# Loads and copies in another order, turns of four entries in the first tile, and two heads routed singly

### Which function is being tuned?

```python
def peer(x, w_pq, subkeys, pu, pv):
    qp = (x @ w_pq).reshape(T, PEER_HEADS, 2, D_PKEY // 2)
    s = jnp.einsum('thcd,hcnd->thcn', qp, subkeys).astype(f32)
    s1, i1 = lax.top_k(s[:, :, 0], PEER_TOPK)
    s2, i2 = lax.top_k(s[:, :, 1], PEER_TOPK)
    cand = (s1[..., :, None] + s2[..., None, :]).reshape(T, PEER_HEADS, PEER_TOPK * PEER_TOPK)
    cidx = (i1[..., :, None] * N_KEYS + i2[..., None, :]).reshape(T, PEER_HEADS, PEER_TOPK * PEER_TOPK)
    top_s, sel = lax.top_k(cand, PEER_TOPK)
    eidx = jnp.take_along_axis(cidx, sel, axis=-1)
    g = jax.nn.softmax(top_s, axis=-1)
    u = pu[eidx]
    vv = pv[eidx]
    a = jax.nn.gelu(jnp.einsum('thkd,td->thk', u, x).astype(f32))
    return jnp.einsum('thk,thkd->td', (g * a).astype(vv.dtype), vv).astype(x.dtype)
```

### Which lines change?

The store of the bias table to scratch moves behind seven groups of loads on SyncE's queue. ScalarE copies the second chunk of the streams' queries ahead of the first gate's exponential, and TensorE makes the third and fourth chunks of the streams' queries before the first round. The first tile's rounds are cut into halves of four entries, and each piece of the prompt's work stands in a half of its own. Heads 0 and 1 of the streams are routed one after the other, and the routing of experts is cut into two pieces. Two pieces more of the last tile's routing come after the first tile (`LATE`).

```diff
-LATE = 6
+LATE = 8
-PARTS = [(2, 0, 2, 0), (2, 2, 2, 2), (2, 4, 4, 4), (0, 4, 4, 0), (0, 0, 4, 4), (1, 4, 4, 0), (1, 0, 4, 4)]
+PARTS = [(2, 0, 1, 0), (2, 1, 1, 1), (2, 2, 2, 2), (2, 4, 4, 4), (0, 4, 4, 0), (0, 0, 4, 4), (1, 4, 4, 0), (1, 0, 4, 4)]
...
 def query_steps():
-    steps = [[("qs", 3), ("sc", 2, 3)], [("y", a, 0), ("y", a, 1)], [("y", b, 0), ("y", b, 1)],
-             [("hnT", t, i) for t in (a, b) for i in range(2)] + [("qq", 8)],
-             [("qq", 9), ("qq", 10)], [("qq", 11), ("qq", 12), ("sc", a, 2)], [("qq", 13), ("qq", 14)],
...
+    steps = [[("y", a, 0)], [], [("y", a, 1)], [("sc", 2, 2)], [("y", b, 0)], [("sc", 2, 3)], [("y", b, 1)], [],
+             turns[:2], turns[2:]]
+    steps += [[("qq", i)] for i in (8, 9, 10, 11)]
+    steps += [[("qq", 12), ("sc", a, 2)]] + [[("qq", i)] for i in (13, 14, 15)]
...
+    return steps + [[]] * (2 * ROUNDS - len(steps))
...
             load_w(wbuf["W0"], w_in_of["iq"], "iq")
-            was_read(sp, "bvec")
-            sp.dma_start(d["scratch"][:, :, 0:511], over(bvec, 1, P)).then_inc(bvec_out, 16)
             load_w(wbuf["W1"], w_in_of["ak"], "ak")
...
             load_w(wbuf["W3"], w_in_of["av"], "av")
+            was_read(sp, "bvec")
+            sp.dma_start(d["scratch"][:, :, 0:511], over(bvec, 1, P)).then_inc(bvec_out, 16)
             sp.wait_ge(bvec_out, 16)
...
             heads_turned(1)
+            stream_queries(1)
             gate_exp(0)
-            stream_queries(1)
             gate_exp(1)
             stream_queries(2)
+            stream_queries(3)
...
             stream_queries(2)
-            scores(2, 2)
-            for i in range(ROUNDS):
+            stream_queries(3)
+            for i in range(2 * ROUNDS):
...
-                weigh(0, i, i == 0, i == ROUNDS - 1)
+                g = i % 2
+                weigh(0, i // 2, i < 2, i // 2 == ROUNDS - 1, 0, range(HALF * g, HALF * g + HALF))
...
-            for i in range(2):
-                route_subkeys(2, i)
-                route_pairs(2, 2 * i, 2)
-                route_experts(i)
+            for e in range(2):
+                route_subkeys(2, 0, (e,))
+                route_pairs(2, e, 1)
+                route_experts(e, 0)
+                route_experts(e, 1)
+            route_subkeys(2, 1)
             steps = routing_steps()
-            for i in range(ROUNDS):
-                dots(0, ORDER[0], i)
+            for i in range(2 * ROUNDS):
+                g = i % 2
+                dots(0, ORDER[0], i // 2, 0, range(HALF * g, HALF * g + HALF))
                 for step in steps[i]:
                     take_step(*step)
```

More of the change, by code:

```diff
@@ L123, in psum_plan @@
     add("V", "sc21")
-    add("A", "qs2")
-    add("V", "sc22")
+    add("A", "qs2", "qs3")
     for what, *k in sum(query_steps(), []):
@@ L133, in query_steps @@
     a, b = ORDER[1:]
-    steps = [[("qs", 3), ("sc", 2, 3)], [("y", a, 0), ("y", a, 1)], [("y", b, 0), ("y", b, 1)],
-             [("hnT", t, i) for t in (a, b) for i in range(2)] + [("qq", 8)],
-             [("qq", 9), ("qq", 10)], [("qq", 11), ("qq", 12), ("sc", a, 2)], [("qq", 13), ("qq", 14)],
-             [("qq", 15), ("qq", 4), ("sc", a, 3)], [("qq", 5), ("qq", 6)], [("qq", 7), ("qq", 0), ("sc", a, 1)],
-             [("qq", 1), ("qq", 2)], [("qq", 3), ("sc", a, 0)], [("sc", b, 2), ("sc", b, 3)], [("sc", b, 1)],
-             [("sc", b, 0)]]
@@ L140, in query_steps @@
-    return steps + [[]] * (ROUNDS - len(steps))
+    turns = [("hnT", t, i) for t in (a, b) for i in range(2)]
+    steps = [[("y", a, 0)], [], [("y", a, 1)], [("sc", 2, 2)], [("y", b, 0)], [("sc", 2, 3)], [("y", b, 1)], [],
+             turns[:2], turns[2:]]
+    steps += [[("qq", i)] for i in (8, 9, 10, 11)]
+    steps += [[("qq", 12), ("sc", a, 2)]] + [[("qq", i)] for i in (13, 14, 15)]
+    steps += [[("qq", 4), ("sc", a, 3)]] + [[("qq", i)] for i in (5, 6, 7)]
+    steps += [[("qq", 0), ("sc", a, 1)]] + [[("qq", i)] for i in (1, 2, 3)]
@@ L143, in routing_steps @@
+    steps += [[("sc", a, 0)], [("sc", b, 2)], [("sc", b, 3)], [("sc", b, 1)], [("sc", b, 0)]]
+    return steps + [[]] * (2 * ROUNDS - len(steps))
 def routing_steps():
     a, b = ORDER[1:]
[L146 to L149, removed]
@@ L150, in routing_steps @@
-    late = [[("pairs", b, 4)], [("experts", 5)], [("subkeys", b, 1)], [("subkeys", b, 0)], [("pairs", b, 0)],
-            [("experts", 6)]]
-    assert len(steps) == ROUNDS and len(late) == LATE
+    steps = [[("pairs", 2, 2)], [("experts", 2, 0), ("experts", 2, 1)], [("y", a, 0)], [("y", a, 1)],
+             [("subkeys", 2, 2)], [("y", b, 0)], [("subkeys", 2, 3)], [("y", b, 1), ("norm",)],
+             [("pairs", 2, 4)], [("pairs", 2, 6)], [("experts", 3, 0)], [("experts", 3, 1)], [], [], [],
+             [("subkeys", a, 2)], [], [], [], [("subkeys", a, 3)], [("pairs", a, 4)], [("pairs", a, 6)],
+             [("experts", 4, 0)], [("subkeys", a, 1)], [("experts", 4, 1)], [], [], [("subkeys", a, 0)],
+             [("pairs", a, 0)], [("pairs", a, 2)], [("experts", 5, 0)], [("experts", 5, 1)]]
@@ L153, in routing_steps @@
+    late = [[("subkeys", b, 2)], [("subkeys", b, 3)], [("pairs", b, 4), ("pairs", b, 6)], [("experts", 6, 0), ("experts", 6, 1)],
+            [("subkeys", b, 1)], [("subkeys", b, 0)], [("pairs", b, 0), ("pairs", b, 2)], [("experts", 7, 0), ("experts", 7, 1)]]
+    assert len(steps) == 2 * ROUNDS and len(late) == LATE
     return steps + late
@@ L791, in _, with weights_of @@
             heads_turned(1)
+            stream_queries(1)
             gate_exp(0)
-            stream_queries(1)
             gate_exp(1)
             stream_queries(2)
+            stream_queries(3)
             gflat = gates.rearrange("p t h k -> p t (h k)")
-            def weights_of(done, n, t, e0):
-                for s in range(SLOTS):
+            def weights_of(done, n, t, e0, places=range(SLOTS)):
+                for s in places:
                     count = done + s + 1
@@ L823, in step_exps @@
                 for what, *k in steps[i]:
-                    if what == "experts":
+                    if what == "experts" and k[1] == 0:
                         gate_exp(k[0])
@@ L832, in _ @@
                     for i in range(ROUNDS):
[L833 to L841, removed]
+                        for g in range(2):
+                            for what, *k in query_steps()[2 * i + g]:
+                                if what == "hnT":
+                                    turned(*k)
+                                elif what == "qq":
+                                    read(f"qq{k[0]}", qqT[:, k[0], :], ACT.Copy, bank(f"qq{k[0]}")[:, 0:PROMPT])
+                            weights_of(i * SLOTS, n, t, i * SLOTS, range(HALF * g, HALF * g + HALF))
+                            step_exps(2 * i + g)
                 else:
@@ L847, in _ @@
                             if 2 * i + h < LATE:
-                                step_exps(ROUNDS + 2 * i + h)
+                                step_exps(2 * ROUNDS + 2 * i + h)
                     with act.Fori(late, WROUNDS) as i:
@@ L1190, in prompt_query, with weigh @@
                 end(last)
-            def weigh(n, i, first, final, h=0):
+            def weigh(n, i, first, final, h=0, places=range(SLOTS)):
                 done = (n * ROUNDS + i) * SLOTS if n == 0 else n * HK + i * WIDE + h * SLOTS
-                for s in range(SLOTS):
+                for s in places:
                     pe.wait_ge(diag_ok, done + s + 1)
@@ L1222, in _ @@
                         prompt_query(*k)
-                    elif what == "qs":
-                        stream_queries(*k)
                     elif what == "y":
@@ L1597, in _, with route_subkeys, route_pairs @@
             sv = svals.rearrange("p (h c) k -> p h c k", c=2)
-            def route_subkeys(t, i):
+            def route_subkeys(t, i, heads=(0, 1)):
                 filled(dve, f"sc{t}{i}")
                 b = bank(f"sc{t}{i}")
[L1602 to L1609, removed]
+                q = [2 * e + c for e in heads for c in range(2)]
+                r = [4 * i + c for c in q]
+                last = top16([svals[:, c, :] for c in r], [sidx[:, c, :] for c in r],
+                             [b[:, P * c:P * c + P] for c in q], [sw[:, c, :] for c in q])
+                if heads[-1] == 1:
+                    done(last)
+                else:
+                    link(last)
+            def route_pairs(t, h0, n):
+                if n > 1 or h0 % 2:
+                    was_read(dve, f"sc{t}{(h0 + n - 1) // 2}")
                 for h in range(h0, h0 + n):
@@ L1615, in route_pairs, with route_experts @@
                            [candf[:, h - h0, :] for h in r], [cand2[:, h - h0, :] for h in r]))
-            def route_experts(part):
+            def route_experts(part, c):
                 t, h0, n, pos = PARTS[part]
                 lo, m = PK * h0, PK * n
[L1621 to L1627, removed]
-                g = gates[:, t, pos:pos + n]
```

(49 more changed lines are left out.)

### What did one profiled run look like?

One profiled execution on the slowest core, in us unless ns is written; L12 is line 12 of the kernel. 1 busy time (PEld: TensorE's weight loads), 2 busy tenths in 40 slices (PEclk: granted clock), 3 DMA queues, 4 the chain that ended last, 5 costly groups with the idle time before them and its releaser, 6 DMA issues.

```text
span 1352.2 us, 12839 instructions
## 1 busy us (share of the span) xinstructions
PE 1145.0 (85%) x3320; PEld 557.9 (41%) x3320; DVE 799.5 (59%) x1850; ACT 448.3 (33%) x1346; POOL 691.0 (51%) x898
## 2 busy tenths in 40 slices
PE   6499999997998999999696886988877888888786
PEld 4265666656544555544332332322222222222222
DVE  5135612559755965786979979555555555455544
ACT  2012202220323242433343434443344433343443
POOL 1010000212335546456668865877776777778770
PEclk9799989998899999989887887999998999999999
DMA  6694230417888999999999999999999999999995
GB/s 177 147 340 169 86 141 0 156 55 288 329 346 332 388 398 382 374 359 397 385 426 425 424 425 425 426 427 426 426 425 425 426 426 427 425 426 426 425 427 245
DMA packets 70174, 459.11 MB, mean 340 GB/s; under 512 B 7428, under 2 KB 15976, under 8 KB 18160
## 3 DMA queue, kind: packets, MB, share of 16 engines
q0 software_dynamic: 55296, 402.68, 71.8%
q1 hardware_dynamic: 13984, 55.17, 12.0%
q10 hardware_dynamic: 848, 0.71, 0.2%
HBM read 450.82 MB, written 7.71 MB: 339 GB/s over the span
## 4 chain that ended last, share of the span: by engine, by line
PE 42%; DMA 34%; POOL 8%; DVE 7%; issue 4%; ACT 3%; ACTq 0%; POOLq 0%; SPq 0%; DVEq 0%
DMA arena<-in_peer_uv,arena 30%; PE ps L1200 18%; PE ps L892 6%; PE ps L898 5%; PE ps L1189 4%; DMA arena<-in_w_in 4%; POOL arena L625 3%; PE ps L1112 3%; POOL arena L624 2%; DVE arena L1655 2%; ACT arena L814 1%; POOL arena L618 1%; POOL arena L601 1%; PE ps L1169 1%; PE ps L1044 1%
## 5 line engine op out<-in xcount | busy, mean ns | idle before, releaser
L1200 PE MATMUL ps<-arena 128*128 128x512 f32 x1536 | 743.5, 626 | 155.7 <-ACT arena L814 155.7
L1655 DVE CUSTOM_DVE_ANT_0 arena<-arena 128x1024 f32<-128x1024 f32 x384 | 469.1, 1235 | 359.4 <-DMA arena<-in_peer_uv,arena 358.3
L1200 PEld LDWEIGHTS ps<-arena 128*128 128x128 f32 x1536 | 285.1, 196 | 606.5 <-ACT arena L814 318.4
L625 POOL DMA_INDIRECT arena<-in_peer_uv,arena x256 | 301.7, 1179 | 56.2 <-issue 51.4
L806 ACT ACTIVATE arena<-arena 128x1 f32<-128x1 f32 x384 | 77.0, 200 | 435.3 <-DVE arena L1655 434.5
L814 ACT ACTIVATE arena<-arena 128x128 f32<-128x128 f32 x384 | 154.2, 402 | 20.7
L601 POOL DMA_INDIRECT arena<-in_peer_uv,arena x128 | 142.6, 1114 | 26.9 <-issue 22.4
L892 PE MATMUL ps<-arena 128*128 128x384 f32 (+1 forms) x336 | 114.6, 498 | 18.3 <-DMA arena<-in_w_in 18.1
L676 ACT ACTIVATE arena<-ps 128x512 f32<-128x512 f32 (+2 forms) x63 | 30.5, 510 | 281.6 <-PE ps L1189 98.0
L808 ACT ACTIVATE arena<-arena 128x1 f32 (+1 forms) x384 | 113.0, 294 | 31.4
L624 POOL TENSOR_TENSOR arena<-arena 128x1 f32<-128x1 f32 x256 | 104.1, 407 | 14.1 <-POOL arena L618 8.3
(11 more groups left out here) (234 smaller groups left out, 747.6 us busy)
## 6 DMA issues: line engine op xcount, KB each, us to landing
arena<-in_w_in SPq DMA_DIRECT2D x8, 2048.0 KB, 9.9
arena<-in_w_pq SPq DMA_DIRECT2D x6, 2048.0 KB, 8.2
arena<-in_peer_uv,arena POOLq DMA_INDIRECT x384, 27.2
arena<-in_w_out SPq DMA_DIRECT2D x4, 1024.0 KB, 6.1
arena<-in_state_C SPq DMA_DIRECT2D x1, 2064.0 KB, 7.5
out_new_C_s<-arena SPq DMA_DIRECT2D x1, 2064.0 KB, 6.6
arena<-in_cache_k SPq DMA_DIRECT2D x4, 512.0 KB, 9.9
arena<-in_cache_v SPq DMA_DIRECT2D x1, 2048.0 KB, 8.8
```

Of the source, the lines that this page charges most:

```text
L625: nc.gpsimd.indirect_dma_start(slots[HALF * g + s], None, d["peer_uv"], bass.IndirectOffsetOnAxis(ap=isl[g][:, s:s + 1], axis=0)).then_inc ...
L1200: last = mm(ps[:, BANKS + half, :], diag[:, s, :], slots[SLOTS * h + s][:, DM + 512 * half:DM + 512 * half + 512], start=first and s == 0, ...
L1655: v.tensor_tensor_reduce(slots[k][:, 0:DM], slots[k][:, 0:DM], hn[t], 1.0, 0.0, ALU.mult, ALU.add, aslot[:, s:s + 1]).then_inc(a_ok, 1)
```

### How fast was the old version?

| what | before |
|---|---|
| time, median of 3 runs | 1352.15 us |
| the profiled execution's own time | 1354.05 us |
| its span | 1352.2 us |
| TensorE (PE) busy | 1145.0 us, 85% |
| VectorE (DVE) busy | 799.5 us, 59% |
| GpSimd (POOL) busy | 691.0 us, 51% |
| ScalarE (ACT) busy | 448.3 us, 33% |
| gathered by GpSimd's queue | 402.68 MB |
| HBM read | 450.82 MB |
| chain that ended last | PE 42%, DMA 34%, POOL 8%, DVE 7% |

### What happened to the run time?

Run time went down by 2.4%.

The changed kernel takes 1319.2 us (median of 4 runs, 1317.29 to 1322.73) against 1352.64 us for the kernel before, timed beside it: a ratio of 0.9758, with an interval from 0.9725 to 0.9792. It is faster by 33.4 us.

What follows compares the result with a forecast made beforehand. TensorE was taken to bound the kernel up to the first gather, then the gathers, their queue full at 425 GB/s in later tiles. 1352 - 17 (store) - 7 (first head) - 15 (first tile) = 1313 us, between 1298 and 1330.

Steps and rivals of the forecast that it cites:

- Its frame: Whole kernel: TensorE sets the pace up to the first gather, then the gathers do, with their queue full at 425 GB/s later.
- 17 us for the store: Early TensorE wait of 18.13 us for the second weight load: nearly vanishes, 17 us gained as the store's readers may wait.
- 7 us for the first head: Routing of the streams' first two heads, 15.8 us together: one alone takes about half, first gather some 7 us earlier.
- 15 us net for the first tile: First tile's gather rounds: gain from spread projections less the cost of split queries, taken as 15 us.
- a gain of 15 us by the projections: First tile, 55 us from 353: queue at 308 GB/s loses 15 us; one projection per round brings most back.
- a cost of some 10 us by the queries: Later in the first tile: TensorE waits twice for ScalarE, 1.33 us each, over eight rounds, some 10 us.
- slots that are full by then hide a part: First tile's query rounds: full slots hide part of the some 10 us of added TensorE waits for ScalarE.
- The way to a slower kernel that the prediction named: Late store holds readers 18 us, each of 32 halves waits some 2.7 us: about 1366 us; slower had chance 0.04.

### Why was the prediction right, and which of its sizes were off?

The prediction was 1313 us, between 1298 and 1330, and the time is 1319.2 us. Its frame held in the main: TensorE sets the pace up to the first gather, an earlier gather moves the end, and the later tiles run at 425 GB/s before and after. In the first tile it held only in part: where TensorE makes the prompt's queries between the products with gathered rows, TensorE sets the pace, and not the gathers' queue. The main cause of the outcome is the place of the bias table's store. Before, TensorE stood idle for 18.1 us at 47 us until a weight load behind that store landed. With the store moved alone the kernel took 1330.3 us against 1349.9 us, and with the store put back alone the changed kernel took 1343.5 us. So the store is worth 20 to 24 us of the 33.4, and the rest of the change 8 to 11 us.

Three terms made the sum: 17 us for the store, 7 us for the first head, and 15 us net for the first tile. The last was a gain of 15 us by the projections and a cost of some 10 us by the queries, of which full slots were to hide a part. These two do not give 15 us net, unless all of the cost is hidden or the gain is larger than was said; the forecast took the 15 us without a reason for that.

- **The store, 17 us forecast: too small.** It brought 20 to 24 us. The forecast took off some time for the store's readers, but TensorE waited for none of them: VectorE waited 4.54 us for the store at 81 us, off TensorE's path. And it counted only the idle time. Products of the second weight load that took 7.10 and 6.90 us for 16 on either side of the gap ran as 32 in 10.57 us without it, some 3.4 us less. In the window from 40 to 66 us the clock granted to TensorE was 0.66 in the kernel before, with the gap, and 1.00 in the changed kernel, without one. A second fall of the clock, told below, makes some 3 us more.
- **The first head routed alone, 7 us forecast: right.** With the first two heads routed together again the first gather was issued at 304.77 instead of 297.28 us, and the kernel took 1326.0 us, 6.8 more. Of these 7.5 us, 1.2 were there before the routing, as the streams' queries began at 277.91 instead of 276.76 us; so the routing itself is worth 6.3 us.
- **The projections one to a half, 15 us forecast: half of it is theirs.** A half is four entries, an entry one gathered row of each token. With the projections in pairs again the kernel took 1327.7 us, so the pairs cost 8.5 us. The forecast counted what the queue lost in the kernel before and put nearly all of it down to the projections. In the 100 us from the first gather the queue moved 330 GB/s before and 408 in the changed kernel (332 with the store moved alone, 412 with it put back alone), and 374 with the projections in pairs. At 425 GB/s the step from 330 to 408 is worth 18.4 us, and the spread of the projections 8.0 of them.
- **The queries one to a half, some 10 us of cost forecast, a part hidden: nothing was hidden.** With two queries ahead of every other half the kernel took 1305.9 us, 13.3 less than the changed kernel and the fastest of this study. TensorE makes a query, ScalarE copies it out and only then turns to the weights of the next entries, and TensorE waits 1.3 us for that; one query to a half means two such waits to eight entries. 21.4 us of them became 9.5 in pairs, and of these 11.9 us the time from the first gather to the end shows 10.9. The step that failed is "slots that are full by then hide a part". In this stretch the queue ran at 356 GB/s, so full slots wait for TensorE, and what TensorE loses is not made up: the queue later runs at 425 GB/s at most.

The way to a slower kernel that the prediction named, readers of the late store held up for 18 us and a wait of 2.7 us in each of 32 halves, did not come. TensorE waited for no reader, and the 16 waits among the queries were 1.3 us each in the mean. Its 1366 us can't be followed from its own numbers: 32 waits of 2.7 us alone are 86 us.

Together the prediction took 15 us net for the first tile; from the first gather to the end the traces show 4.9 us (1024.3 and 1019.4), and much the same between the kernel with the store moved alone and the changed kernel with it put back (1023.5 and 1018.7). The two errors, 3 to 7 us too little for the store and some 10 too much for the tile, went against each other. That the sum came out only 6 us off is in part luck.

One thing stays open. By the traces the queue gained 18.4 us in the first 100 us of the gathers, and the split queries cost 10.9 us by the traces, 13.3 by the medians; the difference, 5 to 8 us, is near the 4.9 that the tile gained. Of the 18.4 us some 10 are not the projections', and no run tried them alone. They may come from a part of the change that the forecast gave no term: ScalarE copies the second chunk of the streams' queries ahead of an exponential that waits for VectorE, and TensorE makes the third and fourth before the first round. TensorE's waits up to 350 us (us in total, times, longest) and GpSimd's longest pause ahead of the second set of gathers, each first before and then after, fit that:

```profile
PE ps L1179 <- ACT arena L676: 10.7, 2, 5.8
```

```profile
PE ps L1184 <- ACT arena L681: 0.8, 1, 0.8
```

```profile
356.00 0.18 POOL L590 COPY arena<-arena 128x4 uint32 x1 [17.16 <-ACT arena L814]
```

```profile
317.69 0.18 POOL L595 COPY arena<-arena 128x4 uint32<-128x4 uint32 x1 [9.53 <-ACT arena L820]
```

The first product with gathered rows stands 19.3 us behind the first gather, where it was 25.4 before, though a projection now goes ahead of it.

### What carries over to other kernels?

Look at what stands ahead of the first load that an engine waits for: one slow transfer at the head of a queue cost more here than the whole order of a tile. Where one engine makes something that another must copy before it goes on with the first one's next operands, each such exchange has a price, here 1.3 us; put several together and pay it once, but do not let the piece grow so long that the slots of a saturated queue stay taken (two projections in a row, 13.9 us, did, and cost 8.5 us). Where the rest of a kernel runs at its queue's limit, as here, expect both a later start of the queue and what it loses ahead of the limit at the end: with the store moved alone the first gather came 25.3 us earlier and the traced span was 26.1 us shorter.

### What did the runs show of the hardware that was not expected?

The store of 2 MB is slow by itself. In the kernel after it is alone on the queues from 47 to 75 us, and the window shows what it moves:

```profile
47.00:75.00 28.00, 28.00 (x157) 18.21 (x157) 9.52 (x32) 3.06 (x7) 2.68 (x3) 1.00 0.46 53
```

The DMA engines are 0.46 busy at 53 GB/s, and from its issue at 34.62 us to the next step of SyncE at 81.20 us, which waits for it, are 46.6 us. In the kernel before a weight load behind it landed only at 65.5 us, 47.7 us after SyncE began to issue it. The Trainium skill, "DMA: Bandwidth & Descriptors", section "Rules for kernel authors", says that the slowest dimension of a transfer that isn't of size 1 sets on how many of the 16 DMA engines it can run; here that dimension is 8, the heads. A share of 0.46, just under 8/16, agrees with it; no run here shows the engines one by one, nor the store in another shape. The number of engines would not be the whole reason: 53 GB/s at a share of 0.46 of 16 engines is 7.2 GB/s for a busy one, where the gathers' 425 GB/s are 26.6 for each of 16. The same page of the Trainium skill, section "Queues, rings and completion order", says that each DMA engine takes a ring's descriptors in their order, which fits the load that waited behind the store.

A second gap in the clock was not foreseen. In the 30 us from 160 us TensorE was busy throughout, and the granted clock was 0.83 in the kernel before and 0.83 in the changed kernel with the store put back; in the same work of the five kernels with the store moved, from 139 us, it was 0.94 to 1.00. In the kernel before it stood at 0.50, the level of 1.2 GHz, from 170 to 176 us, and in the changed kernel from 149 to 152 us, in the same work. This is some 3 us of the 24.3 us by which the streams' queries start earlier. What brings it about was not tried.
